# DeltaNet's chunk inverse by two 64-row halves and the square between them, and new written orders for all engines

## The chip, the cores and the metric

The kernel runs on the 8 cores of one Trainium2 chip. Each pair of cores takes one prompt sequence of the batch; both cores of a pair run the whole recurrent chain over its 32 blocks of 128 tokens, and each owns half of the blocks for attention, for the output projection and for the FFN. Each core also takes 16 of the 128 sampled sequences (8 new tokens each, 2048 cached). The metric is the device time of the slowest core in microseconds; lower is better. An execution lasts about 3.1 ms.

## The reference, cut to what matters

One decoder layer: a modulated RMSNorm, one input projection, a stick-breaking attention group (8 heads of 64) and a gated DeltaNet group (4 heads of 128) side by side, an output projection, and a gated ConvFFN. The change touches the DeltaNet group alone:

```python
kb = kc * bc[..., None]
a_mat = jnp.where(strict, jnp.einsum('nbhid,nbhjd->nbhij', kb, kc) * decay, 0.0)
rhs = jnp.concatenate([vc * bc[..., None], kb * jnp.exp(g)[..., None]], axis=-1)
sol = lax.linalg.triangular_solve(a_mat + jnp.eye(c, dtype=f32), rhs,
                                  left_side=True, lower=True, unit_diagonal=True)
...
def step(s, inp):
    u, kcum, intra_c, qd, kd, gl = inp
    v_new = u - jnp.einsum('bhcd,bhde->bhce', kcum, s)
    o = jnp.einsum('bhcd,bhde->bhce', qd, s) + jnp.einsum('bhij,bhje->bhie', intra_c, v_new)
    s = s * gl[..., None, None] + jnp.einsum('bhcd,bhce->bhde', kd, v_new)
    return s, o
```

For a strictly lower triangular A the inverse of I + A is the product (I - A)(I + A^2)(I + A^4)..., which ends once the power reaches the number of rows. The kernel takes chunks of 128 tokens, which gives the same outputs as the reference's 64.

## The kernel before, in words

A core's program has three parts: a set-up, the mixer (projections, conv, DeltaNet, attention over the prompt, attention over the cache, and the modulation rows for what follows) and the FFN part. In the mixer and the FFN part each engine runs a set of streams, Python generators of one step at a time: `n` norm, `p` projections, `c` conv, `s` silu, `g` gates, `m` inverse, `d` state, `o` DeltaNet's output, `a` and `b` attention (scores; weights and values), `h` attention for two boundary rows, `e` sampled sequences, `M` modulation, `l` cache loads, `w` weights, `k` key loads. The dictionary `ORDER` (at the end of the file) holds one string for each engine: `weave` takes the next step of the stream that a letter names. On PE a digit behind a letter names which of three PSUM banks the step takes. So all engines run down a fixed order and wait on semaphores for what they need; nothing is chosen at run time.

DeltaNet goes over blocks b = -1 (the sampled sequences) and 0 to 31 (the prompt). `gates` makes PT0, the negated transposed matrix of a block for four heads side by side (128 x 512, f32), and P0, its transpose through PE and ScalarE. `inverse` then squares: at each level PE multiplies PT by P (`mP`), ScalarE copies the result to SBUF (`Pn`); PE multiplies P by PT (`mT`), VectorE copies it (`PTn`); PE multiplies the new P with the running product MT (`mM`), VectorE adds it to MT. POOL makes the first MT, PT0 plus the identity. There are 6 levels for a prompt block, 2 for b = -1; the last level has no `mT`, and its sum goes to MTb in bf16. That is 17 steps of PE a prompt block, each of 4 matmuls of 128 x 128 x 128 in f32. `state` then takes MTb: `dW` (keys by state), `dV` (MTb by W), `O` and `dK`, and the state goes on to the next block.

The attention runs over 288 units (a pair of query blocks, a group of four heads, one key block), the newest key block first. For each, PE makes scores, ScalarE takes an exponential and a logarithm, PE adds the running sum by a triangle of -1, ScalarE takes the exponential, PE multiplies with the values. The 16 pieces `M` at the end each load 512 KB of w_ada into CE, the conv's buffer, and need conv to be done.

The parts that the change and the steps of the prediction touch: `levels` (L255), the buffers P0, PT0, Pn, PTn, MT, MTb, the tick lists `inv_act`, `inv_dve`, the bank uses `"m"`, the four generators `inverse` in `mixer_pe`, `mixer_act`, `mixer_dve` and `mixer_pool`, and `ORDER`.

Of the kernel before, what the change touches and what calls it, by code (L numbers as in the profile page):

```python
# [253 lines left out]
def levels(b):  # L254
    return 6 if b >= 0 else 2  # L255
# [36 lines left out]
def describe(nc, top):  # L292
# [556 lines left out]
    inv_act = Ticks(sem("inv_act"), [("P", b, lev) for b in BLK for lev in range(1, levels(b) + 1)])  # L849
    inv_dve = Ticks(sem("inv_dve"), [x for b in BLK for lev in range(1, levels(b) + 1) for x in ([("T", b, lev)] if lev < levels(b) else []) + [("M", b, lev)]])  # L850
# [77 lines left out]
    def mod_last(p):  # L928
# [11 lines left out]
              [(("mM", b, lev), 1, inv_dve.at("M", b, lev))]],  # L940
# [208 lines left out]
    def mixer_pe(pe):  # L1149
# [130 lines left out]
        def inverse():  # L1280
            for b in BLK:
                P_, PT_ = P0, PT0
                for lev in range(1, levels(b) + 1):
# [7 lines left out]
                    for h in range(4):  # L1291
                        ins = pe.matmul(hs(g.ap, h), lhsT=hs(PT_, h), rhs=hs(P_, h), start=True, stop=True)
                    ins.then_inc(g.full, 1)
                    yield
                    if lev < levels(b):
                        g = bank("mT", b, lev)
                        pe.wait_ge(*g.vacant())
                        for h in range(4):
                            ins = pe.matmul(hs(g.ap, h), lhsT=hs(P_, h), rhs=hs(PT_, h), start=True, stop=True)
# [10 lines left out]
                    for h in range(4):  # L1310
                        ins = pe.matmul(hs(g.ap, h), lhsT=hs(P_, h), rhs=hs(MT, h), start=True, stop=True)
# [3 lines left out]
        def state():  # L1315
            b16, m16 = S8b, vnm
            for h in range(4):
# [16 lines left out]
                pe.wait_ge(*inv_dve.at("M", -1, 2))  # L1334
# [21 lines left out]
            for b in range(NB):  # L1356
# [15 lines left out]
                pe.wait_ge(*inv_dve.at("M", b, levels(b)))  # L1372
# [211 lines left out]
    def mixer_act(act):  # L1584
# [70 lines left out]
        def gates():  # L1655
            for b in BLK:
# [52 lines left out]
                yield  # L1709
                act.wait_ge(*bank("gP", b).ready())  # L1710
                act.activation(out=P0[:], in_=bank("gP", b).ap, func=AF.Copy).then_inc(*gate_act.tick("P0", b))
                yield

        def inverse():
            for b in BLK:
                for lev in range(1, levels(b) + 1):
                    g = bank("mP", b, lev)
                    act.wait_ge(*g.ready())
                    act.activation(out=Pn[lev % 2][:], in_=g.ap, func=AF.Copy).then_inc(*inv_act.tick("P", b, lev))
                    yield  # L1720

# [162 lines left out]
    def mixer_dve(dve):  # L1884
# [199 lines left out]
        def inverse():  # L2084
            for b in BLK:
                for lev in range(1, levels(b) + 1):
                    if lev < levels(b):
                        g = bank("mT", b, lev)
                        dve.wait_ge(*g.ready())
                        dve.tensor_copy(out=PTn[lev % 2][:], in_=g.ap).then_inc(*inv_dve.tick("T", b, lev))  # L2090
# [5 lines left out]
                    if lev < levels(b):  # L2096
                        dve.tensor_tensor(out=MT[:], in0=g.ap, in1=MT[:], op=ALU.add).then_inc(*inv_dve.tick("M", b, lev))
                    else:
                        if b == 1:
                            dve.wait_ge(*st_act.at("vs", 3))  # L2100
# [1189 lines left out]
```

## Time and profile before

| | us |
| --- | --- |
| median of 3 runs | 3143.53 (3134.28 to 3146.31) |
| the profiled execution | 3143.28 |
| its span on the slowest core (core 0) | 3141.7 |
| spans of the 8 cores | 3090.5 to 3141.7 |
| mean granted TensorE clock of core 0 | 0.946 |

The profile is of one execution, read on core 0. "Busy" is time in which an engine executes; matmuls are pipelined, so TensorE counts as busy until the last one in flight ends. An f32 matmul stands in the trace as two, and a group of them in the timeline starts with the first and lasts until the end of the last. The form `128*128` ahead of a matmul's shapes is rows by columns of its stationary operand. All instructions carry one line number, that of a helper, so groups are told apart by the names of what they write and read: `po`, `pt` and `z` are PSUM banks, `AR` holds the attention's buffers, `CE` the conv's.

### The profile page before, as it was taken

The numbers are of one execution on the slowest core, as the hardware profiler recorded it, in microseconds if no ns is written. First come the engines' busy times: TensorE is split into PE (matmuls) and PEld (weight loads), VectorE is DVE, ScalarE is ACT, GpSimd is POOL, SyncE is SP. The second block draws the span as 40 slices with busy tenths as digits, with TensorE's granted clock in tenths as the row PEclk, the third lists the DMA queues.
The fourth block names the chain that finished last, engine by engine and source line by source line (L and its number), as shares of the span: only waits on it lengthen the run. The fifth ranks groups of instructions, "written<-read, shape, count | busy, mean of one in ns | idle before, by whom it ended". The sixth has DMA issues, their size and how long they took to land.

```text
span 3141.7 us, 61173 instructions; the slowest of 8 cores (3090.5 to 3141.7 us)
## 1 busy us (share of the span) xinstructions
PE 2555.5 (81%) x23179; PEld 1885.0 (60%) x23179; DVE 2079.0 (66%) x4424; ACT 2007.3 (64%) x3694; POOL 991.2 (32%) x879
## 2 busy tenths in 40 slices
PE   1477887888888888898988888888863999899986
PEld 0246666666666666766666666676642656566563
DVE  2477776777767676677677666645422777777775
ACT  0243564766767687787887787768872555555562
POOL 0243332332432332332232222221213434333343
PEclk9678998999999999999999999989996999999997
DMA  9322312233443533542342443585798911112211
GB/s 159 86 81 75 79 50 64 68 86 84 88 93 80 102 80 76 110 102 55 88 95 66 107 105 88 124 160 117 136 170 163 161 61 61 61 61 65 85 35 54
DMA packets 201370, 289.07 MB, mean 92 GB/s; under 512 B 32048, under 2 KB 147588, under 8 KB 201079
## 3 DMA queue, kind: packets, MB, share of 16 engines
q0 software_dynamic: 67184, 106.46, 21.2%
q1 hardware_dynamic: 133895, 178.70, 19.3%
q8 instruction: 186, 3.05, 0.4%
q14 instruction: 105, 0.86, 0.1%
HBM read 336.94 MB, written 54.60 MB: 125 GB/s over the span
## 4 chain that ended last, share of the span: by engine, by line
PE 28%; DVE 25%; ACT 19%; issue 11%; DMA 8%; POOL 7%; another core or an unknown queue 2%; SPq 1%; DVEq 0%; POOLq 0%; ACTq 0%
PE pt L156 14%; PE po L156 8%; PE z L156 6%; ACT AR L156 6%; DVE CE L156 5%; DVE C L156 4%; ACT E L156 3%; POOL E L156 3%; DVE AR L156 2%; DMA AR<-krec 2%; DMA xt<-krec 2%; ACT Fc L156 2%; DVE A L156 2%; DVE sc L156 2%
## 5 line engine op out<-in xcount | busy, mean ns | idle before, releaser
L156 ACT ACTIVATE AR<-z 128x1024 bf16<-128x1024 f32 (+1 forms) x576 | 570.2, 999 | 139.9 <-PE z L156 129.1
L156 ACT ACTIVATE AR<-AR 128x1024 bf16<-128x1024 bf16 (+3 forms) x299 | 305.6, 1022 | 12.4 <-DVE AR L156 9.9
L156 PE MATMUL z<-AR,cbf 128*128 128x512 bf16 (+1 forms) x1120 | 300.3, 387 | 13.3 <-ACT AR L156 12.9
L156 DVE TENSOR_TENSOR AR<-AR 128x1024 bf16<-128x1024 bf16 x256 | 207.1, 809 | 100.6 <-ACT AR L156 85.3
L156 DVE SCALAR_TENSOR_TENSOR C<-pt,wfc,C 128x256 f32<-128x256 f32 x394 | 185.8, 480 | 62.8 <-ACT C L156 56.0
L156 POOL DMA_INDIRECT SK<-cache_k,s_idx x64 | 63.7, 996 | 486.0 <-PE pt L156 329.6
L156 PE MATMUL z<-QTa,AR 128*128 128x256 bf16 (+1 forms) x1152 | 171.4, 273 | 52.5 <-DMA AR<-krec 27.3
L156 POOL TENSOR_TENSOR E<-E,C 128x512 f32<-128x512 f32 (+1 forms) x99 | 120.1, 1213 | 295.0 <-ACT E L156 295.0
L156 DVE SCALAR_TENSOR_TENSOR CE<-pt,wdc,CE 128x256 f32<-128x256 f32 (+1 forms) x390 | 177.3, 461 | 32.7 <-ACT CE L156 23.9
L156 PE MATMUL z<-wdn,A 128*128 128x512 bf16 x704 | 164.8, 379 | 17.0 <-DVE A L156 16.9
L156 PE MATMUL pt<-winb,HR 128*128 128x512 bf16 (+1 forms) x792 | 167.3, 354 | 7.6 <-DVE CE L156 2.1
L156 PE MATMUL pt<-HR,winb 128*128 128x259 bf16 (+1 forms) x1040 | 135.1, 277 | 44.7 <-DVE CE L156 15.9
L156 DVE SCALAR_TENSOR_TENSOR C<-po,wfc,C 128x256 f32<-128x256 f32 x310 | 146.7, 480 | 26.3 <-ACT C L156 20.9
L156 ACT ACTIVATE CE<-CE 128x1024 f32<-128x1024 f32 (+1 forms) x144 | 141.3, 982 | 26.3 <-DVE CE L156 25.1
L156 PEld LDWEIGHTS z<-QTa,AR 128*128 128x128 bf16 x1152 | 101.4, 99 | 81.8 <-DMA AR<-krec 37.3
L156 PEld LDWEIGHTS z<-AR,cbf 128*128 128x128 bf16 x1120 | 96.2, 100 | 84.9 <-ACT AR L156 15.9
L156 ACT ACTIVATE C<-pt,wfc 128x256 f32<-128x256 f32 (+1 forms) x218 | 98.4, 459 | 74.2 <-DVE A L156 38.1
L156 PE MATMUL pt<-MT,Pn 128*128 128x128 f32 x992 | 138.3, 283 | 7.1 <-DVE CE L156 3.3
L156 PEld LDWEIGHTS pt<-HR,winb 128*128 128x128 bf16 x1040 | 94.1, 101 | 78.1 <-DVE CE L156 24.5
L156 PEld LDWEIGHTS pt<-MT,Pn 128*128 128x128 f32 x992 | 124.7, 195 | 15.6 <-DVE CE L156 5.4
L156 PE MATMUL pt<-Pn,PTn 128*128 128x128 f32 x872 | 123.9, 287 | 6.0 <-DVE CE L156 2.0
L156 PE MATMUL pt<-h2T,wup 128*128 128x258 bf16 (+1 forms) x984 | 121.7, 270 | 8.7 <-DVE C L156 3.7
(558 smaller groups left out, 6653.4 us busy)
## 6 DMA issues: line engine op xcount, KB each, us to landing
AR<-krec SPq DMA_DIRECT2D x288, 192.0 KB
xt<-xp SPq DMA_DIRECT2D x47, 512.0 KB, 3.6
krec<-rec SPq DMA_DIRECT2D x32, 384.0 KB, 2.6
xt<-krec SPq DMA_DIRECT2D x30, 384.0 KB
xr<-x1d SPq DMA_DIRECT2D x34, 256.0 KB, 3.3
CE<-w_ada POOLq DMA_DIRECT2D x16, 512.0 KB, 9.7
x1d<-xt SPq DMA_DIRECT2D x16, 512.0 KB, 3.2
yp<-yo SPq DMA_DIRECT2D x32, 256.0 KB, 2.4
```

Source lines behind the costliest of these rows:

```text
L156: ins = make(*a, **kw)
```

## The change

For prompt blocks the inverse is taken by halves. With T1 and T2 the inverses of the two diagonal triangles of 64 rows, and A21 the square below the diagonal, the whole inverse has T1 and T2 on the diagonal and -T2 A21 T1 in the square. So: 5 levels instead of 6, on two 64 x 64 triangles of each head, which lie in partitions 0 to 63 and 64 to 127 of one bank; each of `mP`, `mT`, `mM` is 8 matmuls of 64 x 64 x 64 instead of 4 of 128, and what is copied or added has 256 columns instead of 512. Then three new steps: `X` (the square by one inverse, 4 matmuls, copied by ScalarE), `N` (4 transposes of the other, copied by VectorE) and `L` (their product, 4 matmuls, written by VectorE into MTb's upper right square). ScalarE writes the two diagonal squares of MTb (`B`, two instructions). PE has 17 m steps a prompt block before and after. P0 has two buffers, MT is split into MT0 (POOL's) and MT, POOL's addition waits for level 1 of the block before instead of its last, and the start zeroes MTb. Block -1 keeps 2 levels, on halves too.

`ORDER` is written anew for all engines in both parts. Every letter stands as often as before in every string, but for ScalarE's `m` (194 before, 227 after). In PE's mixer string, digits left out (2697 letters), the 549 letters m stand in 408 separate groups before and in 406 after; the last m comes after 259 letters a before, and after 235 after, and 38 letters e and 24 letters h more follow it. In ScalarE's string 60 letters a follow the last m before, 108 after.

```diff
 def levels(b):
-    return 6 if b >= 0 else 2
+    return 5 if b >= 0 else 2
...
-    P0, PT0 = sb(m0, "P0", [128, 512], F32), sb(m0, "PT0", [128, 512], F32)
-    Pn = ring(m0, 2, "Pn", [128, 512], F32)
-    PTn = ring(m0, 2, "PTn", [128, 512], F32)
-    MT = sb(m0, "MT", [128, 512], F32)
+    P0, PT0 = ring(m0, 2, "P0", [128, 512], F32), sb(m0, "PT0", [128, 512], F32)
+    Pn = ring(m0, 2, "Pn", [128, 256], F32)
+    PTn = ring(m0, 2, "PTn", [128, 256], F32)
+    MT0, MT = sb(m0, "MT0", [128, 512], F32), sb(m0, "MT", [128, 256], F32)
...
@@ mixer_pe, inverse @@
+            def lo(t, h, k):
+                return t[k * 64:k * 64 + 64, h * 64:h * 64 + 64]
+
+            def on(t, h, k):
+                return t[k * 64:k * 64 + 64, h * 128 + k * 64:h * 128 + k * 64 + 64]
...
                     for h in range(4):
-                        ins = pe.matmul(hs(g.ap, h), lhsT=hs(PT_, h), rhs=hs(P_, h), start=True, stop=True)
+                        for k in range(2):
+                            ins = pe.matmul(lo(g.ap, h, k), lhsT=at(PT_, h, k), rhs=at(P_, h, k), start=True, stop=True)
...
                     for h in range(4):
-                        ins = pe.matmul(hs(g.ap, h), lhsT=hs(P_, h), rhs=hs(MT, h), start=True, stop=True)
+                        for k in range(2):
+                            ins = pe.matmul(lo(g.ap, h, k), lhsT=lo(P_, h, k), rhs=at(MT0 if lev == 1 else MT, h, k), start=True, stop=True)
+                    ins.then_inc(g.full, 1)
+                    at = lo
+                    yield
+                if b >= 0:
+                    g = bank("mX", b)
+                    pe.wait_ge(*g.vacant())
+                    pe.wait_ge(*inv_dve.at("M", b, 5))
+                    for h in range(4):
+                        ins = pe.matmul(lo(g.ap, h, 0), lhsT=P0[b % 2][64:128, h * 128:h * 128 + 64], rhs=lo(MT, h, 1), start=True, stop=True)
+                    ins.then_inc(g.full, 1)
+                    yield
+                    g = bank("mN", b)
+                    pe.wait_ge(*g.vacant())
+                    for h in range(4):
+                        ins = pe.transpose(out=lo(g.ap, h, 0), in_=lo(MT, h, 0), identity=identf[0:64, 0:64])
+                    ins.then_inc(g.full, 1)
+                    yield
+                    g = bank("mL", b)
+                    pe.wait_ge(*g.vacant())
+                    pe.wait_ge(*inv_act.at("X", b))
+                    pe.wait_ge(*inv_dve.at("N", b))
+                    for h in range(4):
+                        ins = pe.matmul(lo(g.ap, h, 0), lhsT=lo(PTn[0], h, 0), rhs=lo(Pn[0], h, 0), start=True, stop=True)
...
@@ mixer_pe, state @@
-                pe.wait_ge(*inv_dve.at("M", b, levels(b)))
+                pe.wait_ge(*inv_act.at("B", b))
+                pe.wait_ge(*inv_dve.at("L", b))
...
@@ mixer_act, gates and inverse @@
+                if b >= 2:
+                    act.wait_ge(*bank("mX", b - 2).ready())
                 act.wait_ge(*bank("gP", b).ready())
-                act.activation(out=P0[:], in_=bank("gP", b).ap, func=AF.Copy).then_inc(*gate_act.tick("P0", b))
+                act.activation(out=P0[b % 2][:], in_=bank("gP", b).ap, func=AF.Copy).then_inc(*gate_act.tick("P0", b))
...
-                    act.activation(out=Pn[lev % 2][:], in_=g.ap, func=AF.Copy).then_inc(*inv_act.tick("P", b, lev))
+                    act.activation(out=Pn[lev % 2][:], in_=g.ap[:, 0:256], func=AF.Copy).then_inc(*inv_act.tick("P", b, lev))
...
+                if b >= 0:
+                    g = bank("mX", b)
+                    act.wait_ge(*g.ready())
+                    act.activation(out=Pn[0][0:64, :], in_=g.ap[0:64, 0:256], func=AF.Copy).then_inc(*inv_act.tick("X", b))
+                    yield
...
+                act.wait_ge(*inv_dve.at("M", b, levels(b)))
+                for k in range(2):
+                    rows = slice(k * 64, k * 64 + 64)
+                    ins = act.activation(out=MTb[b % 2][rows, :, rows], in_=v4(MT[:])[rows], func=AF.Copy)
+                ins.then_inc(*inv_act.tick("B", b))
...
@@ mixer_dve, inverse @@
-                        dve.tensor_copy(out=PTn[lev % 2][:], in_=g.ap).then_inc(*inv_dve.tick("T", b, lev))
+                        dve.tensor_copy(out=PTn[lev % 2][:], in_=g.ap[:, 0:256]).then_inc(*inv_dve.tick("T", b, lev))
...
+                        for k in range(2):
+                            rows = slice(k * 64, k * 64 + 64)
+                            ins = dve.tensor_tensor(out=v4(MT[:])[rows], in0=v4(g.ap[:, 0:256])[rows], in1=v4(MT0[:])[rows, :, rows], op=ALU.add)
...
+                    dve.tensor_copy(out=PTn[0][0:64, :], in_=g.ap[0:64, 0:256]).then_inc(*inv_dve.tick("N", b))
...
+                    dve.tensor_copy(out=MTb[b % 2][0:64, :, 64:128], in_=v4(g.ap[:, 0:256])[0:64]).then_inc(*inv_dve.tick("L", b))
...
@@ mixer_pool, start and inverse @@
+            for t in MTb:
+                pool.memset(t[:], 0.0)
...
-                    pool.wait_ge(*inv_dve.at("M", b - 1, levels(b - 1)))
+                    pool.wait_ge(*inv_dve.at("M", b - 1, 1))
                 pool.wait_ge(*gate_dve.at("PT0", b))
-                pool.tensor_tensor(out=v4(MT[:]), in0=v4(PT0[:]), in1=hb4(identf[:]), op=ALU.add).then_inc(*inv_pool.tick("MT", b))
+                pool.tensor_tensor(out=v4(MT0[:]), in0=v4(PT0[:]), in1=hb4(identf[:]), op=ALU.add).then_inc(*inv_pool.tick("MT", b))
```

The strings of `ORDER`, 10 of them, are replaced whole and aren't shown.

## Rows read from the trace of the kernel before

**Rows 1.** The page, busy microseconds, share of the span and instructions.

```profile
PE 2555.5 (81%) x23179; PEld 1885.0 (60%) x23179; DVE 2079.0 (66%) x4424; ACT 2007.3 (64%) x3694; POOL 991.2 (32%) x879
```

**Rows 2.** Busy time by stretch, 300 us to the end; columns in its head.

```profile
core 0: us, PE busy (x) PEld busy (x) DVE busy (x) ACT busy (x) POOL busy (x), PEclk, DMA share, GB/s
300.00:2241.00 1941.00, 1680.35 (x16826) 1312.52 (x16825) 1343.41 (x2901) 1436.37 (x2554) 590.88 (x483) 0.97 0.40 92
2241.00:2365.00 124.00, 85.80 (x735) 55.77 (x734) 38.54 (x59) 90.28 (x95) 13.56 (x15) 0.93 0.84 151
2365.00:2470.00 105.00, 55.26 (x359) 34.69 (x357) 40.03 (x67) 29.55 (x59) 42.61 (x39) 0.74 0.88 160
2470.00:3142.00 672.00, 582.67 (x4302) 384.56 (x4300) 491.83 (x1012) 370.70 (x801) 266.01 (x283) 0.98 0.24 67
...
1600.00:1900.00 300.00, 263.11 (x2650) 200.06 (x2649) 208.31 (x441) 248.72 (x429) 84.28 (x71) 0.98 0.37 92
```

**Rows 3.** Timeline near 1329 us, then the tile Pn (duration ns, first and last start).

```profile
1328.68 1.05 PE L156 MATMUL pt<-MT,Pn 128*128 128x128 f32 x8
1329.57 0.28 PE L156 MATMUL pt<-Pn,PTn 128*128 128x128 f32 x1
...
L156 PEld LDWEIGHTS pt<-MT,Pn x992: 186/192/337, 191.6 to 2239.6; 128*128 128x128 f32 x199
L156 PE MATMUL pt<-MT,Pn x992: 269/275/561, 191.8 to 2239.7; 128*128 128x128 f32 x199
L156 PE MATMUL po<-MT,Pn x560: 272/275/561, 187.8 to 2234.7; 128*128 128x128 f32 x187
```

**Rows 4.** Groups by form: busy us, mean ns of one, idle before; VectorE and ScalarE.

```profile
L156 DVE COPY PTn<-pt 128x512 f32<-128x512 f32 x100 | 68.8, 688 | 43.4 <-PE pt L156 40.6 <-issue 1.9
L156 DVE TENSOR_TENSOR MT<-pt,MT 128x512 f32<-128x512 f32 x101 | 69.2, 685 | 18.8 <-PE pt L156 18.0
L156 DVE TENSOR_TENSOR winb<-E,C 128x256 bf16<-128x256 f32 x11 | 4.6, 418 | 1.6 <-POOL E L156 1.6
L156 DVE SCALAR_TENSOR_TENSOR CE<-pt,wdc,CE 128x128 f32<-128x128 f32 x60 | 20.7, 348 | 2.3 <-ACT CE L156 0.9
L156 DVE SCALAR_TENSOR_TENSOR CE<-pt,wdc,CE 128x256 f32<-128x256 f32 x330 | 156.7, 481 | 30.4 <-ACT CE L156 23.0
L156 ACT ACTIVATE Pn<-pt 128x512 f32<-128x512 f32 x131 | 77.7, 593 | 53.6 <-PE pt L156 51.0 <-issue 1.9
L156 ACT ACTIVATE ssp<-pt 128x256 bf16<-128x256 f32 x43 | 16.5, 383 | 41.0 <-remote 26.3 <-PE pt L156 14.6
L156 ACT ACTIVATE ssp<-ssp 128x256 bf16<-128x256 bf16 x64 | 26.6, 416 | 1.9
```

**Rows 5.** Timeline, narrow passes: start us, duration, engine, form, count.

```profile
1310.43 0.41 PEld L156 LDWEIGHTS pt<-sc,lt 128*128 128x128 f32 x3 [0.61 <-DVE sc L156]
...
1319.72 0.60 PE L156 MATMUL z<-QTa,AR 128*128 128x256 bf16 x4
1320.15 0.55 PE L156 MATMUL pt<-s_QT,SK 128*128 128x16 bf16 x16
...
2241.13 0.40 PE L156 MATMUL po<-AR 128*128 128x64 bf16 x8
```

**Rows 6.** Timeline near 2962 us: full, 32-row and full passes of PE.

```profile
2961.01 1.89 PE L156 MATMUL z<-wdn,A 128*128 128x512 bf16 x8
2962.83 0.43 PE L156 MATMUL pt<-idf,fso 32*128 32x32 f32 x4
2963.20 0.73 PE L156 MATMUL po<-h2T,wup 128*128 128x258 bf16 x5
```

**Rows 7.** Groups by form: the attention's instructions on ScalarE and VectorE.

```profile
L156 ACT ACTIVATE AR<-z 128x1024 bf16<-128x1024 f32 x544 | 551.6, 1023 | 133.8 <-PE z L156 123.1 <-DVE AR L156 3.3 <-remote 1.9
L156 ACT ACTIVATE AR<-AR 128x1024 bf16<-128x1024 bf16 x272 | 287.8, 1058 | 2.1
L156 DVE TENSOR_TENSOR AR<-AR 128x1024 bf16<-128x1024 bf16 x256 | 207.1, 809 | 100.6 <-ACT AR L156 85.3 <-PE z L156 10.1 <-issue 2.5
```

**Rows 8.** Timeline of POOL: first and last of 14 w_ada loads.

```profile
2253.82 0.94 POOL L156 DMA_DIRECT2D CE<-w_ada  x1 [11.01 <-PE pt L156]
...
2361.80 0.87 POOL L156 DMA_DIRECT2D CE<-w_ada  x1 [5.65 <-PE pt L156]
```

**Rows 9.** Waits of POOL: total us, times, longest.

```profile
POOL MT L156 <- DVE MTb L156: 109.0, 22, 11.8
```

More of the change, by code:

```diff
@@ L1298, in inverse @@
                         for h in range(4):
-                            ins = pe.matmul(hs(g.ap, h), lhsT=hs(P_, h), rhs=hs(PT_, h), start=True, stop=True)
+                            for k in range(2):
+                                ins = pe.matmul(lo(g.ap, h, k), lhsT=at(P_, h, k), rhs=at(PT_, h, k), start=True, stop=True)
                         ins.then_inc(g.full, 1)
@@ L1333, in state @@
                 yield
-                pe.wait_ge(*inv_dve.at("M", -1, 2))
+                pe.wait_ge(*inv_act.at("B", -1))
                 pe.wait_ge(*st_dve.at("Ws", h))
@@ L2095, in inverse @@
                     dve.wait_ge(*g.ready())
-                    if lev < levels(b):
-                        dve.tensor_tensor(out=MT[:], in0=g.ap, in1=MT[:], op=ALU.add).then_inc(*inv_dve.tick("M", b, lev))
-                    else:
-                        if b == 1:
-                            dve.wait_ge(*st_act.at("vs", 3))
-                        if b >= 2:
-                            dve.wait_ge(*st_act.at("vn", b - 2))
-                        dve.tensor_tensor(out=MTb[b % 2][:], in0=v4(g.ap), in1=v4(MT[:]), op=ALU.add).then_inc(*inv_dve.tick("M", b, lev))
+                    if lev == 1:
+                        if b >= 0:
+                            dve.wait_ge(*inv_act.at("B", b - 1))
+                        for k in range(2):
+                            rows = slice(k * 64, k * 64 + 64)
+                            ins = dve.tensor_tensor(out=v4(MT[:])[rows], in0=v4(g.ap[:, 0:256])[rows], in1=v4(MT0[:])[rows, :, rows], op=ALU.add)
+                        ins.then_inc(*inv_dve.tick("M", b, lev))
+                    else:
+                        dve.tensor_tensor(out=MT[:], in0=g.ap[:, 0:256], in1=MT[:], op=ALU.add).then_inc(*inv_dve.tick("M", b, lev))
+                    yield
+                if b >= 0:
+                    g = bank("mN", b)
+                    dve.wait_ge(*g.ready())
+                    dve.tensor_copy(out=PTn[0][0:64, :], in_=g.ap[0:64, 0:256]).then_inc(*inv_dve.tick("N", b))
+                    yield
+                    g = bank("mL", b)
+                    if b == 1:
+                        dve.wait_ge(*st_act.at("vs", 3))
+                    if b >= 2:
+                        dve.wait_ge(*st_act.at("vn", b - 2))
+                    dve.wait_ge(*g.ready())
+                    dve.tensor_copy(out=MTb[b % 2][0:64, :, 64:128], in_=v4(g.ap[:, 0:256])[0:64]).then_inc(*inv_dve.tick("L", b))
                     yield
```

199 lines of the change are left out of this document (102 added, 97 removed).

## The prediction, made before the change ran

> **What bounds the kernel now.** The terms come from one profiled execution of 3143.28 us, whose slowest core spans 3141.7 us; the 1.6 us around it stay, and it stands 0.25 us from the median of the runs shown (3143.53), so a change of the span is a change of the time. The busy line comes first [rows 1]: TensorE 81%, VectorE 66%, ScalarE 64%. The stretches come second [rows 2]. From 300 to 2241 us (the chunks of DeltaNet with attention beside them) TensorE is busy 87%, ScalarE 74%, VectorE 69%. From 2241 to 2365 us, after the last inverse, ScalarE and TensorE fall to 73% and 69%. 105 us at the hand-over, with the transfers at 88%, and 672 us of FFN follow. Neither is touched but for its order. So the question is what the first stretch, 1941 us, gets shorter by, and how long the tail after it becomes. In that stretch three engines work down written orders and wait for one another; TensorE leads.
>
> The inverse weighs on TensorE. A step of four heads is 8 passes (an f32 matmul is issued as two), and the next step starts 0.89 us later [rows 3]: 0.111 us a pass. The counts of the last factor, 992 and 560, are 194 steps of 8, as 6 x 32 + 2 says [rows 3]. A chunk has 17 steps, 15.1 us; 32 chunks 484 us.
>
> **VectorE and ScalarE.** VectorE gives up 11 instructions of 0.69 us a chunk, ScalarE 6 of 0.60 [rows 4]. After, VectorE has 12 of half the columns (4 squares, 6 additions since level 1 is split in two, N and L): rows of 256 columns take 0.42 us, so 5.0 instead of 7.6 us, -81 us over 32 chunks. ScalarE has 6 copies at 0.383 and two into MTb at 0.416 [rows 4]: 3.1 instead of 3.6 us, -14 us. Had an instruction on half the partitions cost less this would be more; the two bounds are 0.35 (the 128-column row) and 0.48 us (the 256-column multiply-add), -121 and -58 us for VectorE. I take 0.42, the plain two-operand form.
>
> **TensorE.** After, a chunk has 14 steps of 8 small matmuls (16 passes of 64 rows by 64 columns), X and L of 4 (8 passes each) and N of 4 transposes. The trace has no such pass. Bounds: a pass whose moving operand has 16 columns follows the one before at 0.025 us [rows 5]: 16 passes 0.45 us with the 0.028 of the 64-column bf16 pass [rows 5], if the halves lie side by side. With 4 moving columns and 128 f32 columns of weights the loads alone follow at 0.11 us [rows 5] (0.41 less the 0.19 of one [rows 3], over two); by columns 0.056 for 64, and the same by the moving side (half of 0.111), 16 passes 0.90 us, if nothing overlaps. Between: the two passes of one half follow at 0.056, and the other half's first may start 0.028 later, a mean of 0.042 and 0.67 us a step. I take this, since each bound needs one resource to be the only one.
>
> There is a price the old steps don't have. Where the trace goes from a full pass to one of 32 rows, the small one starts 1.82 us after the first of eight full ones of 0.216 (1.89 less 0.38 over seven), 0.09 late; the way back starts 0.37 us after the first of four at 0.062, 0.12 late [rows 6]. I take 0.20 us a pair. The new string has 406 separate groups of m letters on TensorE, so 81 us, 2.5 a chunk. The chunk is then 14 x 0.67 + 2 x 0.45 + 0.2 + 2.5 = 13.0 instead of 15.1 us, -67 us over 32. By the ends: 14 x 0.45 gives 9.9 us (-166 us), 14 x 0.90 gives 16.2 (+35 us).
>
> The Trainium skill (TensorE: Matmul & The Clock Gate, "LDWEIGHTS (loading the stationary operand)") has a weight load cost its columns at 1.2 GHz whatever the rows: 53 ns for 64 columns, 16 loads 0.85 us, near the +35 us end. Its page TensorEngine Tiling (Array Packing), "Key Properties", has different tiles load and multiply in parallel; by that the sum goes to the -166 us end. The trace has no pair of tiles to choose by.
>
> **The order.** I counted the strings. Before, 259 of 288 attention units have been issued when the last m step comes; after, 235. 24 units, 38 sampled-cache letters and 24 halo letters move behind it. On ScalarE a unit is three passes of 1.02 to 1.06 us [rows 7], 24 are 75 us, with the sample and halo letters (0.4 us each, 51 of them) -94 us. On TensorE a unit is 4 x 0.108 + 4 x 0.216 + 8 x 0.029 = 1.53 us; 24 are 37 us, the rest about 20 [rows 3, 5, 6]: -57 us. On VectorE 24 x 0.81 and 74 small ones: -38 us. Other moved steps keep their side of that point; SP's krec loads move along with their units and their ring of four is unchanged.
>
> First stretch, at the shares of now: ScalarE 1436 - 94 - 14 = 1328, by 0.74: -146 us. VectorE 1343 - 38 - 81 = 1224, by 0.692: -172. TensorE 1680 - 57 - 67 = 1556, by 0.866: -144. The smallest of them decides, so the last inverse ends near 2097 us. Tail: ScalarE has 53 units left (108 a steps and 53 z passes at 1.03, the rest 24), 189 us of work. Now the tail is held by 16 modulation pieces: 14 of their loads run from 2253.8 to 2361.8 us behind each other [rows 8], 8.3 us apart, so 133 us for 16; that is covered. At nine tenths busy the tail is 210 us. 2097 + 210 = 2307 where 2365 stands: -58 us.
>
> **Small edits.** POOL's addition now waits for level 1 of the chunk before, not for its end: up to 109 us of POOL standing go [rows 9], with transfers of cached keys queued behind it; POOL is 32% busy, so I count 0, with up to 10 us to gain; what is late there next is the wait for PE on SK. The second P0 is released by X two chunks earlier: no wait. L needs X, one more exchange, in place of level 6: 12 exchanges before and after. B queues on ScalarE after M of level 5 and holds the attention exponentials behind it if that is late; what waits for it is dV, and L is later anyway. 0; if the cover is gone, 0.5 us x 32 = 16 us. The zeroing of MTb: POOL in the start, idle. FFN: same steps in another order, 0, within 10 us either way.
>
> **The rivals.**
> A: the halves lie fully side by side. TensorE no longer leads; ScalarE and VectorE end it at -146 to -172, and ScalarE, with full buffers, keeps the tail at its 189 us: the mixer ends at 2284 to 2258 us where 2365 stands, -81 to -107, about 3049 us. For it: small passes do follow at 0.025. Against: f32 weight loads.
> B, the slower side: the passes of 64 columns run one after another at 0.056. TensorE keeps 1680 - 57 + 35 = 1658, by 0.866: the last inverse at 2215, and the tail adds 210, not 124: 2425 where 2365 stands, +60. With the relief of the other two TensorE may fill up to 0.91: 1822 for 1941, last inverse 2122, -33. The middle is +14 us, 3157. It decides from a step of 0.80 us. For it: weight loads alone at 0.11 for 128 columns. Against: that they share one path also when in two halves is not seen.
> C: no change in total. Work leaves engines but the waits of the written orders, which fill 13% even of TensorE, take their place: the first stretch gives back 112 us instead of 144, to 2129, and the tail, at the 83% of ScalarE's best stretch now [rows 2], takes 228 us: 2357, 3135. For it: no engine is full.
> D: clock. After 2365 the granted share falls to 0.74 where TensorE is sparse [rows 2]. A tail with TensorE half busy could be granted the half clock for part; ScalarE, which leads there, hides it up to a doubling of the 1.53 us a unit; I give it no case of its own.
>
> **How the numbers follow.** Forecast 3143.3 - 58 = 3085 us, own range 3060 to 3112, chance 0.44. A 0.14, C 0.17, B 0.25 (of it a fifth on the fast side). Range 3035 to 3180: below lies a quarter of A, above a fifth of B. Half a per cent, 16 us, is about what a measurement of this kernel can tell from no change. Faster (under 3128): 0.44 + 0.14 + 0.03 + a little of C, 0.63. Same 0.15. Slower 0.22.
>
> **What would show it.** A step of 16 small passes: 0.67 us from its start to the next; 0.45 says A, 0.90 B. Full passes after small ones 0.1 us late. VectorE's Pn/PTn/MT instructions at 0.42 us and ScalarE's at 0.38. The last MTb near 2097 us, with 53 units after it, ScalarE about nine tenths busy until 2307. The forecast is wrong if the last MTb stands after 2150 us, or if the tail passes 230 us.

## The result, and the profile after

The changed kernel takes 3035.25 us (median of 4 runs, 3013.6 to 3072.38) where the kernel before, run beside it, takes 3144.92: a ratio of 0.9628, 95% interval 0.9575 to 0.9681, some 117 us faster. The forecast was 3085 us, -58. Run again later (E12) the ratio is 0.9621 (0.9585 to 0.9657). The direction was right, the size half of what came. Some executions of any kernel here run one to several per cent longer, mostly with a lower granted clock on the cores of one die; the ratios leave them out and the medians hold them, so that without its 3072.38 the changed kernel's median is 3014.24, and the executions of E3 and E8 that count are 3089.96 and 3111.93, and 3038.54 and 3057.74.

The busy line of the page of the changed kernel's profiled execution (3013.6 us) answers [rows 1].

```profile
span 3012.0 us, 68297 instructions; the slowest of 8 cores (2966.8 to 3012.0 us)
...
PE 2405.8 (80%) x26675; PEld 1660.2 (55%) x26675; DVE 2021.0 (67%) x4457; ACT 1984.3 (66%) x3760; POOL 1000.7 (33%) x881
```

Its four stretches answer [rows 2], with the same columns: to the last inverse, to the last attention exponential, to the first matmul on w_up, to the end.

```profile
300.00:1998.00 1698.00, 1460.10 (x19260) 1043.48 (x19258) 1214.97 (x2817) 1326.18 (x2491) 571.76 (x458) 0.95 0.39 92
1998.00:2253.00 255.00, 170.99 (x1622) 108.48 (x1621) 80.58 (x167) 171.79 (x219) 39.26 (x42) 0.87 0.82 154
2253.00:2356.00 103.00, 49.48 (x328) 31.57 (x329) 41.55 (x68) 30.68 (x61) 42.44 (x38) 0.72 0.93 163
2356.00:3012.00 656.00, 576.11 (x4310) 387.51 (x4308) 509.11 (x1009) 369.43 (x800) 264.54 (x280) 0.98 0.24 69
```

The first stretch ends 243 us earlier (1998 for 2241), the tail grows from 124 to 255, the FFN shrinks from 672 to 656. In the first stretch ScalarE did 1326 us and VectorE 1215, as forecast (1328 and 1224), but in 1698 us, so at 78 and 72% where the forecast kept 74 and 69%. TensorE did 1460, not 1556, 86% of the stretch (87% before).

The timeline around one step of 16 small passes answers [rows 3] (start, duration, engine, operation).

```profile
1309.16 0.54 PEld L156 LDWEIGHTS pt<-PTn,Pn 64*64 64x64 f32 x16 [0.80 <-DVE CE L156]
1309.16 0.68 PE L156 MATMUL pt<-PTn,Pn 64*64 64x64 f32 x16 [0.52 <-DVE CE L156]
1309.77 0.29 PEld L156 LDWEIGHTS po<-AR 128*128 128x128 bf16 x8
1309.78 0.41 PE L156 MATMUL po<-AR 128*128 128x64 bf16 x8
```

The groups by form from 300 to 1998 us answer [rows 4].

```profile
L156 ACT ACTIVATE Pn<-pt 128x256 f32<-128x256 f32 x116 | 44.4, 383 | 27.1 <-PE pt L156 24.2 <-remote 1.5
...
L156 DVE COPY PTn<-pt 128x256 f32<-128x256 f32 x78 | 32.8, 420 | 20.4 <-PE pt L156 16.4 <-remote 3.4
...
L156 ACT ACTIVATE Pn<-pt 64x256 f32<-64x256 f32 x25 | 9.3, 373 | 5.2 <-PE pt L156 5.0
...
L156 DVE COPY PTn<-pt 64x256 f32<-64x256 f32 x22 | 9.1, 412 | 6.8 <-PE pt L156 5.6 <-issue 0.7
```

From the step's first pass to the next work is 0.61 us (before 0.89). In the trace the passes of the two halves start 7 ns apart, and each pair 58 ns after the pair before: 0.51 us to the next small step, 0.61 when full passes follow. X and L, whose 8 passes lie in one half, follow each other at 58 ns.

One execution of one core can be 30 us off another, so from here on a stage is read as the median of the eight cores: the end of the last inverse (in every kernel the last write into MTb), the tail from there to the end of the last attention exponential, and the FFN from the first matmul on w_up. Each number is taken from the trace of the profiled execution; "half clock" is the time between 300 us and the last inverse in records whose granted clock is below nine tenths, nearly all of them at the lower level, 1.2 instead of 2.4 GHz.

| kernel, times in us | last inverse | tail | FFN | span | half clock |
|---|---|---|---|---|---|
| before | 2216 | 118 | 673 | 3115 | 98 |
| changed | 1987 | 248 | 655 | 2989 | 154 |
| changed again (E12) | 1987 | 253 | 654 | 2996 | 154 |
| E1 new inverse, old order | 2209 | 125 | 678 | 3123 | 222 |
| E2 old inverse, new order | 2094 | 251 | 653 | 3099 | 111 |
| E3 halves apart | 2054 | 254 | 655 | 3069 | 180 |
| E4 VectorE copies twice | 2009 | 253 | 655 | 3020 | 165 |
| E5 old FFN order | 1995 | 256 | 680 | 3034 | 170 |
| E6 light modulation | 1986 | 224 | 655 | 2968 | 160 |
| E7 half passes, old order | 2183 | 122 | 674 | 3088 | 172 |
| E8 half passes, new order | 1990 | 258 | 653 | 3001 | 152 |
| E9 half Ln, old order | 2205 | 122 | 672 | 3107 | 99 |
| E10 half Ln, new order | 1990 | 252 | 655 | 2994 | 162 |
| E11 three reliefs, old order | 2144 | 125 | 673 | 3050 | 147 |
| E13 no gathers, old order | 2159 | 123 | 677 | 3064 | 68 |
| E14 no gathers, new order | 1930 | 244 | 655 | 2930 | 104 |
| E15 four reliefs, old order | 2073 | 120 | 678 | 2982 | 114 |

So by medians: last inverse -229, tail +130, hand-over (107 to 102) -5, FFN -18. The kernels whose mixer is the changed one up to the last inverse (changed, E12, E5, E6) have it at 1986 to 1995 us, so a difference of ten us or less is read as none.

### The profile page after: what moved, and what is told of

Its sections match the earlier page's. It is cut to its first block, busy times and chain, and to the rows that moved or that the text cites. A ratio compares the mean times of both kernels' runs of the same rounds, so it can differ in the third digit from the quotient of the medians.

```text
span 3012.0 us, 68297 instructions; the slowest of 8 cores (2966.8 to 3012.0 us)
## 1 busy us (share of the span) xinstructions
PE 2405.8 (80%) x26675; PEld 1660.2 (55%) x26675; DVE 2021.0 (67%) x4457; ACT 1984.3 (66%) x3760; POOL 1000.7 (33%) x881
## 4 chain that ended last, share of the span: by engine, by line
PE 37%; DVE 23%; ACT 15%; issue 10%; DMA 7%; POOL 6%; SPq 1%; another core or an unknown queue 0%; DVEq 0%; ACTq 0%; POOLq 0%
PE pt L156 17%; PE po L156 11%; PE z L156 9%; ACT AR L156 6%; DVE CE L156 4%; DVE C L156 4%; DVE AR L156 2%; ACT E L156 2%; POOL E L156 2%; DVE A L156 2%; DVE xt L156 2%; DMA AR<-krec 1%; ACT CE L156 1%; DMA xt<-krec 1%; DVE sc L156 1%
## 5 line engine op out<-in xcount | busy, mean ns | idle before, releaser
L156 PE MATMUL z<-AR,cbf 128*128 128x512 bf16 (+1 forms) x1120 | 308.8, 396 | 16.3 <-ACT AR L156 14.7
L156 DVE TENSOR_TENSOR AR<-AR 128x1024 bf16<-128x1024 bf16 x256 | 214.0, 836 | 125.3 <-ACT AR L156 114.1
L156 PE MATMUL z<-QTa,AR 128*128 128x256 bf16 (+1 forms) x1152 | 176.6, 278 | 70.7 <-DMA AR<-krec 36.4
L156 DVE SCALAR_TENSOR_TENSOR C<-po,wfc,C 128x256 f32<-128x256 f32 x362 | 172.0, 480 | 46.8 <-ACT C L156 40.5
L156 DVE SCALAR_TENSOR_TENSOR C<-pt,wfc,C 128x256 f32<-128x256 f32 x342 | 162.8, 480 | 32.2 <-ACT C L156 26.7
L156 ACT ACTIVATE C<-po,wfc 128x256 f32<-128x256 f32 (+1 forms) x203 | 92.6, 461 | 102.5 <-PE po L156 63.1
L156 ACT ACTIVATE C<-pt,wfc 128x256 f32<-128x256 f32 (+1 forms) x193 | 87.4, 460 | 102.0 <-DVE A L156 52.9
L156 PE MATMUL po<-AR 128*128 128x64 bf16 (+1 forms) x2256 | 117.6, 196 | 9.0 <-ACT AR L156 7.9
L156 ACT ACTIVATE E<-E 128x512 f32<-128x512 f32 (+1 forms) x198 | 119.8, 605 | 5.0
L156 DVE TENSOR_TENSOR A<-E,C 128x512 bf16<-128x512 f32 x88 | 93.8, 1066 | 40.3 <-POOL E L156 40.2
```

What stands on the lines that cost most here:

```text
L156: ins = make(*a, **kw)
```

## The experiments

### E1 and E2: inverse and order taken apart

E1, new inverse in the old order. Its edit, besides the orders:

```diff
-[(("mX", b), ...), (("mN", b), ...), (("mL", b), ...)]
+[(("mN", b), ...), (("mX", b), ...), (("mL", b), ...)]
-ORDER = {...}   # of the changed kernel
+ORDER = {...}   # of the kernel before, one m added on ScalarE for B
```

> The changed kernel with the written orders of the kernel before, mixer and FFN (one B letter is added on ScalarE behind the sixth m of each chunk, and N stands ahead of X on TensorE). Theory 1, the gain in the first stretch is TensorE's: the small passes, whose halves run side by side, take 160 us off TensorE there, so the last inverse ends about 150 us earlier than 2241 us (near 2090) and, with the old tail of 124 us and the old FFN, the time is 2990 to 3030 us, as fast as the changed kernel or faster. Theory 2, the gain is the order's, which lets ScalarE and VectorE run at 78 and 72% instead of 74 and 69%: with the old order the last inverse stands at 2170 us or later, and the time is 3070 us or more.

Measured: 3161.58 us median beside 3149.48, ratio 1.003 (0.9991 to 1.007). Nothing is gained: neither theory 1 nor its 3030 us. Theory 2's numbers hold; its reason, that the order brings the gain, is tried in E2. The stretch from 300 to 2241 us:

```profile
300.00:2241.00 1941.00, 1586.83 (x20050) 1117.11 (x20047) 1271.94 (x2920) 1419.34 (x2605) 589.85 (x483) 0.92 0.41 91
```

Beside [rows 2] TensorE gave up 93 us and VectorE 71, and the stretch did not get shorter: the time went into waits. The clock can have taken back a part: 0.92 granted instead of 0.97, half clock for 222 us instead of 98.

E2, the old inverse in the new order. The expectation names what had to change besides for MT0 to find room in SBUF; a form without that did not fit and has no time.

```diff
+MT0 = sb(m0, "MT0", [128, 512], F32)
...
-pool.wait_ge(*inv_dve.at("M", b - 1, levels(b - 1)))
+pool.wait_ge(*inv_dve.at("M", b - 1, 1))
-ORDER = {...}   # of the kernel before
+ORDER = {...}   # of the changed kernel, without B on ScalarE
```

> The inverse of the kernel before (six levels of 128 rows, 17 steps of full passes, evictions of 512 columns) run in the changed kernel's orders. As there, MT0 is a tile of its own and POOL's addition waits for level 1 only; P6 stands ahead of M5 on TensorE, where X stood. To make room for MT0 the sampled blocks' output is kept in bf16, their row of sums lies over a tile of constants (its first two loads move ten places back in SyncE's order), and the matrix of ones is one column read again. E1 has shown that the small passes in the old order bring nothing. Theory O, the new order is what the gain comes from and the inverse only rides in it: this kernel keeps at least half of it, the last inverse ends at or before 2120 us and the time is 3060 to 3100 us. Theory B, both are needed, since an order is good only for the durations that it was written for: the old steps in the new order hold its neighbours up as the small ones did not, the last inverse ends near 2175 us (2241 less 66 for the moved work), the tail takes 255 us, and the time is 3160 to 3200 us, slower than before.

Measured: ratio 0.9922 (0.9898 to 0.9947), 3127.97 us beside 3151.25. The last inverse, 2094, is theory O's, the tail, 251, theory B's, and the time lies between the two; a fifth of the gain is kept, where theory O asked for half. Last inverse plus tail (the two columns added), the end of the mixer's attention, is 2334 us before, 2334 in E1, 2345 in E2, 2235 with both. The order alone moves work behind the last inverse and gains nothing in the mixer (its 0.8% is the FFN's); the inverse alone gains nothing; both gain 99 us.

Why, the chain of waits shows: the shares by engine and line of the chain that ended last, from 300 to 1990 us. Of the kernel before:

```profile
by line: PE pt L156 18.1%; issue 11.6%; PE po L156 10.8%; DVE CE L156 9.6%; ACT AR L156 7.5%; PE z L156 6.4%; ACT Fc L156 2.5%; DVE sc L156 2.4%; another core or an unknown queue 2.4%; ACT CE L156 2.4%; DVE ssp L156 2.3%; DVE AR L156 2.1%; 
```

Of E1:

```profile
by line: PE pt L156 13.4%; issue 12.3%; ACT AR L156 9.3%; DVE CE L156 8.5%; PE po L156 8.1%; PE z L156 7.1%; ACT CE L156 3.2%; ACT Fc L156 2.3%; DVE sc L156 2.2%; another core or an unknown queue 2.1%; DVE ssp L156 1.9%; DVE AR L156 1.8%; D
```

Of E2:

```profile
by line: PE pt L156 31.2%; PE po L156 16.7%; PE z L156 10.3%; issue 6.5%; DVE CE L156 5.3%; ACT AR L156 4.6%; DVE AR L156 1.9%; DVE sc L156 1.6%; DVE osm L156 1.5%; DMA xt<-xp 1.3%; ACT CE L156 1.2%; ACT Fc L156 1.1%; DVE PTn L156 1.0%; DVE
```

Of the changed kernel:

```profile
by line: PE pt L156 22.5%; PE po L156 13.4%; PE z L156 9.9%; issue 9.8%; ACT AR L156 7.9%; DVE CE L156 6.0%; DVE AR L156 2.4%; DVE sc L156 1.7%; ACT CE L156 1.7%; ACT Fc L156 1.6%; DVE ssp L156 1.4%; DVE osm L156 1.2%; ACT ssp L156 1.0%; DV
```

TensorE's pieces (pt, po and z) make 35% of the chain before, 29% in E1, 58% in E2, 46% in the changed kernel; over the eight cores 33 to 38, 25 to 30, 58 to 61 and 41 to 46%. Before, TensorE was busy 87% of the stretch and on the path for a third of it; with the old inverse in the new order it is on the path for most.

### E7 and E8: the same relief in either order

```diff
-for h in range(4):
+for h in range(2):
     ins = pe.matmul(hs(g.ap, h), lhsT=hs(PT_, h), rhs=hs(P_, h), ...)
...
-act.activation(out=Pn[lev % 2][:], in_=g.ap, func=AF.Copy)
+act.activation(out=two(Pn[lev % 2][:]), in_=dup(g.ap), func=AF.Copy)
```

> The kernel before with every step of the inverse issuing the passes of two of its four heads (the evictions read those two heads twice, so VectorE's and ScalarE's instructions keep their number and size; the DeltaNet results differ). It takes 17 x 4 x 0.111 x 32 = 242 us off TensorE and nothing from the other engines, and unlike E1 it leaves the structure of the steps and their places in the written order as they were. Theory 1, the old order does not pass TensorE's relief on (E1: 0): the time falls by less than 50 us. Theory 2, E1 brought nothing because the new steps stood in places written for others (M5 and N each right behind the step that they need): the old order passes relief on at the rate of the new one (E3: 67 us for some 120), and the time falls by 110 to 170 us.

> The same edit in the kernel of E2 (the old inverse in the changed kernel's orders): 242 us off TensorE. Theory 1: the new order passes it on where the old one does not; the last inverse, near 2094 us in E2 (median of the cores), comes 100 us earlier or more, to where the changed kernel has it (1987) or before, and the time is 2990 to 3030 us. Theory 2: as much as in the old order, within 30 us.

Measured: E7 0.9897 (0.984 to 0.9955), last inverse 33 us earlier; E8 3070.79 us median of 4 (profiled run 3038.54), last inverse 104 us earlier than E2's. Theory 1 of both as to the last inverse; E8's times are all above the 3030 it named. The stretch to the last inverse of E2 on its slowest core:

```profile
300.00:2117.00 1817.00, 1599.58 (x15937) 1268.72 (x15938) 1285.95 (x2803) 1348.72 (x2434) 577.65 (x462) 0.97 0.38 87
```

And of E8:

```profile
300.00:2020.00 1720.00, 1424.98 (x13821) 1047.07 (x13822) 1286.41 (x2801) 1340.86 (x2433) 574.59 (x461) 0.95 0.40 92
```

TensorE's busy time up to the last inverse fell by less than the 242 us reckoned: by 172 in E7 (1669 to 1497) and 181 in E8 (1593 to 1412), medians of the cores. So 33/172, 19%, of the relief comes through in the old order and 104/181, 57%, in the new. This is free of E1's doubt that the new steps stood in places written for others. The time at half clock grew by 74 us in E7 and 41 in E8; if half of that is lost (an estimate, from the two levels of the clock, and the most it can be), the clock makes up some 17 of the 71 us between the two. And E8, without any relief of VectorE, reaches the changed kernel's 1987 us: there something else begins to hold. Its chain up to the last inverse:

```profile
by line: PE pt L156 18.1%; issue 10.3%; PE po L156 9.7%; ACT AR L156 8.6%; PE z L156 7.5%; DVE CE L156 7.1%; DVE sc L156 2.5%; DVE AR L156 2.2%; ACT Fc L156 2.2%; DVE ssp L156 1.8%; DVE PTn L156 1.6%; ACT Pn L156 1.5%; ACT CE L156 1.5%; DMA
```

TensorE holds 35% of it, as much as before the change: a relief takes its engine off the chain and other pieces fill in. So the share of the chain says where a relief begins to count, and is no price for all of it.

### E3 and E4: adding work in the new order

```diff
-for h in range(4):
-    for k in range(2):
+for k in range(2):
+    for h in range(4):
         ins = pe.matmul(lo(g.ap, h, k), lhsT=at(PT_, h, k), rhs=at(P_, h, k), ...)
```

> The changed kernel with the sixteen passes of a step issued as eight of the upper half and then eight of the lower half instead of in turns. Same instructions, same mode switches. Theory 1 (the two halves overlap only as neighbours): a step takes 16 passes of 0.058 us, 0.93 us and the switch, instead of 0.52 to 0.61 from its start to the next; that is 0.4 us x 14 steps x 32 chunks, 180 us of TensorE, at 86% some 210 us in the first stretch, and the time is 3150 to 3240 us. Rival: the queues of the two halves let the lower half's passes run ahead, the step stays below 0.70 us and the time within 1% of the changed kernel. A third: TensorE is no longer what binds, and the steps grow to 0.93 us but the time grows by under 80 us.

Measured: 3114.67 us median of 4 beside 3149.48; last inverse 67 us later. The passes of one half follow at 58 ns and the next work starts 0.895 us after the first. The halves still overlap where they meet: the lower half's first pass starts 0.29 us after the step's first, and its first three passes start 4 to 5 ns from one of the upper half's last four. Without any overlap the sixteen would take 15 x 58 ns and the 0.15 us of the way back, 1.02 us, so it is chance that 0.895 is near the forecast's serial 0.90. The order of issue decides how many passes overlap. The stretch to its last inverse on its slowest core:

```profile
300.00:2087.00 1787.00, 1579.53 (x19280) 1165.22 (x19280) 1218.57 (x2831) 1336.37 (x2494) 575.21 (x462) 0.94 0.39 88
```

A step of sixteen in its timeline:

```profile
1309.12 0.96 PE L156 MATMUL pt<-Pn,PTn 64*64 64x64 f32 x16
```

119 us more of TensorE (1579.5 less 1460.1; 102 by the medians of the cores) come through as 67, 56 to 66%. The time is 79 us above the changed kernel's median, under the third outcome's 80; but its reason, that TensorE no longer binds, does not fit: theory 1's steps did grow, and TensorE holds 58% of the chain (median of the cores; 44 in the changed kernel). Issuing the halves in turns is thus worth 67 us of the gain.

```diff
+dve.tensor_copy(out=jk[:], in_=g.ap[:, 0:256])
 dve.tensor_copy(out=PTn[lev % 2][:], in_=g.ap[:, 0:256])
```

> The changed kernel with a second copy into a spare tile beside six of VectorE's copies in each chunk (the four squares, N and L): 6 x 0.417 x 32 = 80 us of VectorE given back, as much as the change was reckoned to take off. If VectorE, at 72% in the first stretch, is not what binds there, but its copies stand in the chain of the inverse: the first stretch grows by under 40 us. If the three engines hold one another (each addition moves all): by 80 us x 0.8 to 1.4, 65 to 110 us.

Measured: 0.9699 (0.9652 to 0.9747); last inverse 22 us later, 28% of the 80. VectorE is not what binds, but its copies stand in the chain.

### E9 and E10: ScalarE

```diff
-act.activation(out=es, in_=es, func=AF.Ln, bias=1.0)
+act.activation(out=es[:, 0:2], in_=es[:, 0:2], func=AF.Ln, bias=1.0)
```

> The kernel before with ScalarE's Ln pass of each attention unit (1.06 us) on two of the four heads (the attention results differ): about 0.5 us x 288 = 140 us off ScalarE, some 115 of them before the last inverse. If ScalarE, at 74% there, is what the old order's first stretch hangs on, the last inverse ends 80 us or more earlier and the time falls by 100 us or more; if the old order is held by exchanges between all engines at its written places, the time falls by 10 to 60 us.

> The changed kernel with the same edit (the Ln pass of each attention unit on two heads): 140 us off ScalarE. In the tail of 248 us, 53 units, 25 us go if ScalarE's work is what fills it, and under 10 if the way round and the transfers do. In the first stretch, where TensorE's added work came through at about a half (E3) and VectorE's at about a quarter (E4): 25 to 60 us.

Measured: E9 0.9969 (0.9937 to 1.0001), last inverse 11 us earlier; E10 0.9607 (0.9546 to 0.9667), last inverse 1990 and tail 252, both the changed kernel's. ScalarE's busy time before the last inverse fell by 94 us in E9 (1438 to 1344) and 82 in E10 (1327 to 1245), medians of the cores. ScalarE sets neither the first stretch nor the tail: of the 25 to 60 us expected in the new order's first stretch none came, and the tail is the "under 10" of its expectation. E10's tail on its slowest core:

```profile
2006.00:2265.00 259.00, 170.06 (x1636) 108.63 (x1632) 82.33 (x170) 152.79 (x222) 40.72 (x43) 0.85 0.85 154
```

ScalarE has 19 us less to do than the changed kernel's 171.8, and the tail is no shorter.

### E5 and E6: FFN and tail

```diff
-"ffn": {...}   # the changed kernel's orders
+"ffn": {...}   # those of the kernel before
```

> The changed kernel with the FFN orders of the kernel before; the mixer is the changed one. If the 16 us by which the FFN got shorter (656 instead of 672 us from the first matmul on w_up to the end) are its order's: the last stretch is 672 us again and the time 12 to 18 us longer than the changed kernel's. If they are one execution's chance: no difference above 5 us.

Measured: 0.9691 (0.965 to 0.9732); the FFN takes 680 us where the changed kernel takes 655 (672 was expected), with the mixer's stages within 8 us. The FFN's order is worth 18 us (673 to 655) to 25, and it is all that E2 gained.

```diff
-pool.dma_start(out=wm[p % 2], in_=wv[:, :, ...])
+pool.dma_start(out=wm[p % 2][:, 0:1, :], in_=wv[:, 0:1, ...])
```

> The changed kernel with each of the 16 modulation pieces loading an eighth of its weights (128 of 1024 rows; the same rows are multiplied eight times, so TensorE's work is the same, and the FFN gets other modulation values). Theory 1, the tail of 255 us is held by transfers (DMA busy 82%, TensorE waits 45 us for the key loads there, POOL's pieces come one behind the other): it falls to 200 to 215 us, the prediction's 210, and the time by 40 to 55 us. Rival 2, the tail is held by the way round from TensorE to ScalarE and back of each attention unit (ScalarE 67% busy, 53 units in 255 us, 4.8 us a unit): it stays above 245 us, and the time within 10 us of the changed kernel.

Measured: 0.9552 (0.9502 to 0.9602), tail 224 for 248. These weights' transfers hold 24 us of the tail, half of what theory 1 asked for and more than the rival's. The waits in the tail of the changed kernel (us in total, times, longest):

```profile
DVE AR L156 <- ACT AR L156: 93.1, 41, 8.9
ACT AR L156 <- PE z L156: 73.1, 37, 7.9
POOL CE L156 <- PE pt L156: 70.4, 9, 12.1
...
PE z L156 <- DMA AR<-krec: 36.4, 15, 6.2
```

Those of E6:

```profile
DVE AR L156 <- ACT AR L156: 85.7, 42, 10.4
...
ACT AR L156 <- PE z L156: 43.1, 29, 6.5
PE z L156 <- ACT AR L156: 30.8, 38, 1.9
...
PE z L156 <- DMA AR<-krec: 14.4, 5, 6.5
```

With light weights TensorE's wait for the attention's keys (AR<-krec) falls from 36.4 to 14.4 us, and ScalarE's wait for z by 30. What is left looks like the way round between the two; no run shortens it alone.

### E11 to E15: what the old order hangs on

> The kernel before with both cuts at once and a third: the inverse's passes of two heads of four (242 us off TensorE, E7: 33 us of the first stretch), the Ln pass on two heads (140 us off ScalarE, E9: 11 us), and the evictions and additions of the inverse on 256 columns instead of 512 (some 85 us off VectorE and 40 off ScalarE). The DeltaNet and attention results differ. Theory 1, the old order's first stretch hangs on one chain that goes through all engines in turn (TensorE has 36% of it), and when one engine is relieved another's piece takes its place: the three together bring more than their sum, 90 us or more off the first stretch (median end of the last inverse at or before 2125 us, 2216 before). Theory 2, it hangs on something that none of the three touches (transfers, POOL, hops between engines): about the sum, 35 to 60 us.

> The changed kernel once more, unchanged, on the chip of E11: how far one profiled execution stands from another. The medians over the eight cores are expected within 15 us of 1987 us for the end of the last inverse, 248 for the tail and 655 for the last stretch; the ratio to the kernel before within 0.955 to 0.970.

Measured: E11 0.9766 (0.9745 to 0.9787), 72 us off the first stretch, between the theories. It is more than 33 + 11, but the third cut was not made alone; and it is 18% of the 399 us by which the busy times before the last inverse fell (TensorE 188, ScalarE 138, VectorE 73, medians of the cores). E12 as expected.

The next edit, in both orders and then on top of E11:

```diff
+if n >= 2: ...   # no gather; the wait for TensorE ahead of it goes too
-pe.wait_ge(*skp_dma.at(n))
+pe.wait_ge(*skp_dma.at(0))
```

> The kernel before with the gathers of cached keys and values made for the first two of the 64 sampled units only (the later units use the same data, so the sampled attention differs). It frees POOL's queue of 62 waits (259 + 120 us from 300 to 2000 us) and takes 106 MB of transfers away; no work leaves TensorE, VectorE or ScalarE. E11 has left open what holds the old order, with 467 us off the three engines and 72 us gained. Theory 1, POOL's queue, in which qnb, hb, kdc and Yk stand behind the gathers' waits for TensorE, and the transfers: the last inverse comes 60 us or more earlier (median 2156 or before, 2216 before). Theory 2, the written order itself, each exchange of the chain at its place: under 25 us.

> The same edit in the changed kernel. In the tail of 248 us, where the light modulation weights brought 24 us (E6), 10 gathers' worth of transfers and POOL's waits go: 10 to 35 us. In the first stretch, theory 1: 20 us or more; theory 2: under 15.

> E11 (half of the inverse's passes and evictions, Ln on two heads) and no gathers, in the old order. If POOL's queue and transfers were the part of the chain that E11 did not touch, the gains open each other up: the last inverse at 2080 us or before (E11 2144). If the hops and the places of the order hold it: within 25 us of the sum of E11's and E13's gains.

Measured: E13 0.9772 (0.9716 to 0.9828), 57 us off the first stretch, 3 short of theory 1's bound; E14 0.9381 (0.9311 to 0.9451), again 57 us, and 4 off the tail where 10 to 35 were expected; E15 0.9557 (0.9447 to 0.9666), 2073 us, 143 us off, beside 72 + 57 = 129, which meets both its expectations and decides nothing. So the gathers cost either order the same: they are not what made the old one deaf. (They are POOL's waits and 66 MB of transfers, 289.07 to 223.50 MB over the execution, not the 106 of the expectation, which is all that POOL's queue moves; the two were not told apart.) With every engine and the gathers relieved, the old order's last inverse is still 86 us behind the changed kernel's. That need be no more than the 24 units that it still holds: E2, which moves them and gains nothing in the mixer, has its last inverse 122 us earlier. By the end of the mixer's attention, which holds the same work in all, E15 is at 2193, 42 us ahead of the changed kernel and 19 behind E14. What keeps the old order from passing on more than a fifth of what is taken off TensorE was not found; that it is the places in the written order is what is left, argued and not shown.

## Why the prediction was right or wrong

- **VectorE and ScalarE, right in their sums.** 0.42 and 0.38 us a form, 1215 and 1326 us in the stretch for 1224 and 1328. The parts of VectorE's sum miss both ways: by E2's stretch 57 us moved behind the last inverse for 38, and the inverse gave up 71 for 81. That half the partitions might cost less was priced as a bound: 412 ns for 64x256 beside 420, so not. (The bound's -121 us is -109 by its own terms, 7.6 less 12 x 0.35 a chunk.)
- **TensorE's passes, mis-sized.** A mean of 0.042 us a pass was taken, 0.67 a step; measured 0.51 (0.61 with the way back to full passes, which the forecast books apart). With 0.51 in its place the forecast's own sum gives 10.7 us a chunk and -139 us for -67, and from E2 to the changed kernel, in the same order, TensorE's busy time falls by as much (1599.6 to 1460.1). The moved work was 81 us (1680 to 1600) for 57. The choice of a middle value "since each bound needs one resource to be the only one" failed: passes of one half do follow at 58 ns, and the other half's lie inside that time. Of the two rules weighed, both hold, each for its own case: 8 pairs of 58 ns, 0.46 us. The Trainium skill (TensorE: Matmul & The Clock Gate, "LDWEIGHTS (loading the stationary operand)") reckons a weight load by its columns alone, by which 64 columns are 53 ns, an estimate from that page. The 58 ns are near it, and no run here tells whether the load or the moving side sets them. The Trainium skill (TensorEngine Tiling (Array Packing), "Key Properties") has different tiles load weights and multiply in parallel, and the 7 ns between the halves agree.
- **The switch, right in size.** From a full 128x128 bf16 pass to a small one 0.149 us and back 0.151, where neighbours follow at 0.056 to 0.058: 0.19 a pair for 0.20.
- **"at the shares of now ... The smallest of them decides", the step that failed.** It takes each engine's busy share as a constant and the engine with the smallest gain as the one that sets the end: 2097 us, where the last inverse stood at 1998. TensorE's mis-sized passes did not do this. With 1460 for 1556 its own term is -255 (1460 / 0.866 = 1686 us), but the rule takes the smallest, and ScalarE's -146 stays: 2095. ScalarE did the work reckoned (1326 for 1328) at 78% instead of 74. E9 and E10 show that ScalarE sets nothing in either order; E1 and E7, that TensorE's relief is worth 7 to 33 us in the old order; E2 and E8, that it is worth about 105 in the new. So no share of the order before prices a relief in another order. What goes with the worth is TensorE's part of the chain of waits, which the forecast had not read by engine: 35% before, 58% in E2. TensorE's own term, -255, is near the -243 seen and wrong all the same as a rule, as E1 shows.
- **The tail, 210 for 248 to 255,** past the 230 that the forecast named as a sign of being wrong. The 53 units were right and ScalarE's work nearly (171.8 us busy for 189), "nine tenths busy" was not: 67%. The stretch 2241 to 2365 of [rows 2] had 73%, and 189 / 0.73 is 259. The forecast explained the 73% by the modulation chain and took the chain to be covered; E6 gives its transfers 24 us, E10 gives ScalarE none. What holds the rest stays open.
- **FFN, 0 within 10; measured -18,** outside the bound (E5).
- **The sum.** From the forecast to the profiled 3013.6 us: 99 us less in the first stretch, 45 more in the tail, 2 less at the hand-over, 16 less in the FFN. That the time came out no further off is luck: the tail's miss hides near half of the first stretch's.
- **The rivals.** A has the passes right in kind (0.51 us a step for its 0.45), and its 3049 us is the nearest to 3035; its reason (ScalarE and VectorE end the stretch at their shares) is not what the runs show. C's mechanism, waits of the written orders in the place of work, is what E1 shows in full, in the order of before. B's serial passes are in no run in full; in E3 ten of a step's sixteen are. D, the clock, was given no case: half clock rose from 98 to 154 us, and to 222 in E1, so it may take back a part of a relief of TensorE; how much was not tested alone.
- **The range** (from 3035) holds the 3035.25 us only at its very edge; the second measurement, 3031.66, lies below it.

## What to carry to other kernels

Where engines work down written orders, the busy share of the leading engine does not say what its relief is worth: read how much of the chain of waits it holds, stage by stage, and read it again after each relief, since it falls. A faster step may bring nothing until the orders are worked out anew for it, and a new order little until the step is faster; judge the two together, and test a planned saving by leaving work out in the order at hand first. For the tail, take the share that the same kind of stretch has now, not the best one.

## What the runs showed of the hardware

- Two f32 passes in different 64 by 64 corners start 7 ns apart, pairs 58 ns apart. The same passes sorted by half follow at 58 ns, but for three pairs where the halves meet (0.895 us to the full passes behind the step, for 0.61).
- VectorE and ScalarE take nearly as long for 64 partitions as for 128 (412 and 420 ns, 373 and 383 ns).
- Less work on TensorE went with more time at the lower clock (98 us before, 172 in E7, 222 in E1; 111 in E2, 152 in E8, 154 changed). But E3, which puts work back, has 180, and kernels with the same inverse and order differ by 16, so what sets it is not shown. With the gathers gone it fell (68 in E13, 104 in E14), and so did the spread of the last inverse over the cores (2194 to 2241 us before, 2146 to 2164 in E13).
